# The first norm of a two-layer diffusion backbone: another order of fetches, a weight block split in halves, and context rows between the units of the latent rows

## The chip, the cores and the metric

The kernel runs on one core of one Trainium2 chip. The metric is the device time of one launch in microseconds. The median of three runs of the kernel before is 1847.76 us (1846.87 to 1848.14). The core's engines run side by side, each through its own list of instructions: TensorE (PE: matrix products; PEld is its weight load), VectorE (DVE), ScalarE (ACT), GpSimd (POOL) and SyncE (SP), which here only issues DMAs.

## The reference

Two layers work on 256 latent tokens `x` and 256 context tokens `ctx`, each 1024 wide, in fp32. Only the first sub-layer's entry matters here:

```python
mod_x = (jax.nn.silu(c) @ ada_w[layer] + ada_b[layer])[:, None, :]   # conditioning of the latent rows
mod_c = jax.nn.silu(c_ctx) @ ada_w[layer] + ada_b[layer]             # ... of the context rows
sh1x, sc1x, g1x, sh2x, sc2x, g2x = jnp.split(mod_x, 6, axis=-1)
...
hx = rmsnorm(x, norm_g[layer, 0]) * (1 + sc1x) + sh1x
hc = rmsnorm(ctx, norm_g[layer, 0]) * (1 + sc1c) + sh1c
z = h @ w_in                                                         # for hx and for hc, 1024 -> 1280
```

After it come Fourier mixing and windowed attention, a dense SwiGLU, and in the second layer differential attention and a mixture of eight expert SwiGLUs with two experts for each token.

## The kernel before

The 512 token rows are four tiles of 128: tiles 0 and 1 are `x`, tiles 2 and 3 are `ctx`, in the tensor `residual` (`RES`). All weights of the first stages pass through the six slots of `w_raw`, 1 MB each. `raw_order` lists the blocks in the order in which SP fetches them; block n goes into slot n mod 6 and waits until the block six places ahead has been used. A block is either a conditioning block ("ada": 128 rows of `ada_w`, eight of which make one group of 2048 columns) or a weight block ("w"). w0 and w1 are the upper and the lower half of the first 512 columns of `w_in`, w2 and w3 those of the next 512, and w4 is the rest. The first group of ada blocks (0 to 7) gives the shift and the scale of the first norm. SP also issues the `ctx` rows, right behind w1.

A weight is used as two parts: ACT writes `w_hi`, a copy in the rounded fp32 format (`hi_upto`, line 653), and DVE writes `w_lo`, the rest that the rounding left (`lo_upto`, line 1572). The normalised rows are split in the same way into `h_t` (line 678 on ACT, line 1625 on DVE). A product is three matmuls: hi by hi, hi by lo, lo by hi (`split3`).

The first norm runs as follows. ACT squares and sums the `x` rows (line 669), DVE makes the reciprocal root (`rstd`, lines 1581 to 1589), and ACT scales the rows into `xn` (line 688, output `work`). `norm_tr_stage` transposes them on TensorE, 16 transposes (line 1040) into four PSUM banks: four units u of two 128-column blocks each. `modulate` on DVE takes a unit out of PSUM with scale and shift (line 1636, two instructions), ACT copies it to the hi part of `h_t`, and `low(u)` on DVE makes the lo part, which releases TensorE. Stage 0 is `x`, stage 1 is `ctx`.

`linear` multiplies in streams: the first call has stream 0 (tiles 0 and 1) and stream 1 (tiles 2 and 3). Each stream runs kk from 0 to 7, with 2 tiles by 3 matmuls in each kk; kk 0 to 3 use w0, kk 4 to 7 use w1, and the pair kk = 2u, 2u+1 uses unit u. In stream 0, ahead of kk = `at`, the transposes of stage 1 are issued.

Every engine runs its list in the order in which the code is written; semaphores alone tie the lists together. Behind the first norm, all further work of the layer is released by such semaphores (`used`, `lo_done`, `ada_used`, `scores`), none by a time of its own.

Of the kernel before, what the change touches and what calls it, by code (L numbers as in the profile page):

```python
# [15 lines left out]
F32 = mybir.dt.float32  # L16
# [116 lines left out]
def backbone(nc, x, c, ctx_in, c_ctx, ada_w, ada_b, norm_g, mix_in_w, mix_out_w, win_sink, diff_qkv_w,  # L133
# [124 lines left out]
    def sem(name):  # L258
        return stack.enter_context(nc.semaphore(name))
# [7 lines left out]
    hi_done = sem("hi_done")  # L267
    lo_done = sem("lo_done")
    used = sem("used")

    x_in = sem("x_in")
    ctx_in_sem = sem("ctx_in_sem")
# [137 lines left out]
            return v.rearrange("p (k u n) -> p k u n", k=dims[0], u=2)[:, :, dims[3], :]  # L410
        return v.rearrange("p (k n) -> p k n", k=dims[0])

    raw_order = [("ada", a) for a in range(5)] + [("w", 0)] + [("ada", a) for a in range(5, 8)]
    raw_order += [("w", r) for r in range(1, 5)]
    raw_order += [("ada", a) for a in range(8, 28)] + [("w", 5), ("w", 6)]
    raw_order += [("ada", a) for a in range(28, 32)] + [("w", r) for r in range(7, B_DOUT)]
    raw_order += [("ada", a) for a in range(32, 44)] + [("w", B_DOUT), ("w", B_DOUT + 1)]
# [49 lines left out]
    def _(sp):  # L467
# [5 lines left out]
        for n, (kind, i) in enumerate(raw_order):  # L473
            if n >= RAW:
                was, j = raw_order[n - RAW]
                if was == "w":
                    sp.wait_ge(lo_done, j + 1)
                else:
                    sp.wait_ge(ada_used, j + 1)
            slot = n % RAW  # L480
            if kind == "ada":
                sp.dma_start(WRAW[:, slot, :], ada_block(i)).then_inc(landed[slot], 16)
                continue
            for src, dims, p0, pn in blocks[i]:
                sp.dma_start(slot_view(slot, dims, p0, pn), src).then_inc(landed[slot], 16)
            if i == 1:
                for t in range(XT):
                    sp.dma_start(RES[:, XT + t, :], ctx_in[0, t * P:(t + 1) * P, :]).then_inc(ctx_in_sem, 16)
            if i == 2:
                sp.dma_start(T2[:, 0:448], tables[:, T_TRI:T_TRI + 448]).then_inc(tab_in, 16)  # L490
                sp.dma_start(DFT, tables[:, T_DFT:T_DFT + 1280]).then_inc(tab_in, 16)
                sp.dma_start(SINK[:], win_sink.broadcast_to([P, 8])).then_inc(tab_in, 16)
                sp.dma_start(GSUB[:, 0:1], diff_subln_g.rearrange("a p -> p a")).then_inc(small_in, 16)
                sp.dma_start(RW[:], router_w[0].rearrange("(k p) e -> p k e", p=P)).then_inc(small_in, 16)
# [149 lines left out]
    def _(act):  # L644
        at = [0]

        def hi_upto(n):

            for b in range(at[0], min(n, B_MOE)):
                act.wait_ge(landed[slot_w[b]], land_w[b])  # L650
                if b >= SPL:
                    act.wait_ge(used, b - SPL + 1)
                act.activation(WHI[:, b % SPL, :], WRAW[:, slot_w[b], :], ACT.Copy).then_inc(hi_done, 1)  # L653
            at[0] = max(at[0], n)
# [9 lines left out]
        def square(src, junk, col):  # L664

            if squared[0]:
                act.wait_ge(sq_done, squared[0])
            squared[0] += 1
            act.activation(junk, src, ACT.Square, accum_out=SS[:, col:col + 1]).then_inc(sq_done, 1)

        def norm_hi(s, st, mid=None):

            for u in range(4):
                if u == 2 and mid:
                    mid()
                n = 8 * s + 4 * st + u
                act.wait_ge(tf_ready, n + 1)
                act.activation(HT[:, 0, 2 * u:2 * u + 2, 256 * st:256 * st + 256],
                               TF[s][:, n % 2, :].rearrange("p (k t) -> p k t", k=2), ACT.Copy).then_inc(ht_hi, 1)
# [50 lines left out]
            square(RES[:, t, :], JUNK0, 4 + t)  # L730
        sqrt(4, 2)
        xn(0, 1, range(XT))
        hi_upto(1)
        norm_hi(0, 0, lambda: hi_upto(2))
        act.wait_ge(ctx_in_sem, 32)
        for t in range(XT, TILES):
            square(RES[:, t, :], JUNK0, 4 + t)
        sqrt(6, 2)
        xn(0, 2, range(XT, TILES))
        hi_upto(SPL)  # L740
        norm_hi(0, 1)

        hi_upto(B_MIXIN + 2 + SPL)
        act.wait_ge(used, B_MIXIN + 2)
# [257 lines left out]
    def _(pe):  # L1002
# [41 lines left out]
        def linear(b, src, streams, banks, before=None, done=None, between=None,  # L1044
                   at=5, step=1):

            for i, tiles in enumerate(streams):
                for h in range(2):  # L1050
                    pe.wait_ge(lo_done, b + h + 1)
                    wh = WHI[:, (b + h) % SPL, :].rearrange("p (k n) -> p k n", k=4)
                    wl = WLO[:, (b + h) % SPL, :].rearrange("p (k n) -> p k n", k=4)
                    for k in range(4):
                        kk = 4 * h + k
                        if between and i == 0 and kk == at:
                            between()
                        if before:
                            before(i, kk)
                        for t in tiles:  # L1060
                            ins = split3([ps[:, banks + step * t, :]], src[:, 0, kk, t * P:(t + 1) * P],
                                         src[:, 1, kk, t * P:(t + 1) * P], [wh[:, k, :]], [wl[:, k, :]],
                                         kk == 0, kk == 7)
                    if i == len(streams) - 1:
                        ins.then_inc(used, 1)
                    elif h == 1 and done:
                        ins.then_inc(prod_done, 1)
# [17 lines left out]
        def wait_ht(s):  # L1085
            return lambda st, kk: pe.wait_ge(ht_lo, 8 * s + 4 * st + kk // 2 + 1)

        linear(B_MIXIN, HT, [(0, 1), (2, 3)], 0, before=wait_ht(0), between=lambda: norm_tr_stage(0, 1),
               at=7)
        linear(B_MIXIN + 2, HT, [range(4)], 4)  # L1090
        pe.wait_ge(f_copied, 1)
        b = B_MIXIN + 4
# [465 lines left out]
    def _(dve):  # L1558
# [32 lines left out]
        def wait_squares(n):  # L1591

            squared[0] += n
            dve.wait_ge(sq_done, squared[0])
# [4 lines left out]
            dve.wait_ge(bias_in[g % 2], 64 * (g // 2 + 1))  # L1599
            dve.tensor_tensor(MT[:, g % 2, :], ps[:, 7, :], MT[:, g % 2, :], ALU.add).then_inc(ada_out, 1)  # L1600

        def modulate(s, st, mid=None):

            if st == 0:
                if s == 0:
# [20 lines left out]
                                  HT[:, 0, 2 * u:2 * u + 2, cols].bitcast(F32), ALU.subtract).then_inc(ht_lo, 1)  # L1626

            for u in range(4):
                if u == 2 and mid:
                    mid()  # L1630
                n = 8 * s + 4 * st + u
                dve.wait_ge(norm_tr, n + 1)
                if n % 8 >= 2:
                    dve.wait_ge(ht_lo, n - 1)
                for k in range(2):
                    ins = dve.tensor_scalar(TF[s][:, n % 2, 256 * k:256 * k + 256],
                                            ps[:, UNIT_BANK[s][st][u], 256 * k:256 * k + 256],
                                            ACOL[:, st, 2 * u + k:2 * u + k + 1],
                                            COL[:, 16 * st + 2 * u + k:16 * st + 2 * u + k + 1], ALU.mult, ALU.add)
                ins.then_inc(tf_ready, 1)  # L1640
                if u:
                    low(u - 1)
            low(3)

        def gates(p, count):

# [68 lines left out]
        wait_squares(2)  # L1715
        rstd(4, 2, D)
        dve.sem_inc(rstd_ready, 1)
        lo_upto(1)
        ada_rows(0)
        modulate(0, 0, lambda: lo_upto(2))  # L1720
        wait_squares(2)
        rstd(6, 2, D)
        dve.sem_inc(rstd_ready, 1)
        lo_upto(SPL)
        modulate(0, 1)
        dve.wait_ge(tab_in, 48)
        lo_upto(B_MIXIN + 2 + SPL)
        dve.wait_ge(used, B_MIXIN + 4)
# [383 lines left out]
```

## Time and profile before

| | us |
|---|---|
| median of three runs | 1847.76 |
| the profiled execution: its time | 1846.64 |
| its span | 1844.5 |
| TensorE busy in the span | 1708.5 |
| VectorE busy | 474.6 |
| ScalarE busy | 386.5 |

The profile is one execution. Its span runs from the first to the last instruction on record; 2.1 us of the run's time lie around it. A row of the timeline gives start, duration, engine, line and operation, and in brackets how long the engine had been idle and what ended that. The granted clock of TensorE is 1.00 at its upper level (2.4 GHz) and 0.50 at its lower (1.2 GHz).

### The profile page before, as it was taken

The numbers are of one execution on the slowest core, as the hardware profiler recorded it, in microseconds if no ns is written. First come the engines' busy times: TensorE is split into PE (matmuls) and PEld (weight loads), VectorE is DVE, ScalarE is ACT, GpSimd is POOL, SyncE is SP. The second block draws the span as 40 slices with busy tenths as digits, with TensorE's granted clock in tenths as the row PEclk, the third lists the DMA queues.
The fourth block names the chain that finished last, engine by engine and source line by source line (L and its number), as shares of the span: only waits on it lengthen the run. The fifth ranks groups of instructions, "written<-read, shape, count | busy, mean of one in ns | idle before, by whom it ended". The sixth has DMA issues, their size and how long they took to land. (4 is left out here: it accounts for less than half of the span.)

```text
span 1844.5 us, 33189 instructions
## 1 busy us (share of the span) xinstructions
PE 1708.5 (93%) x14872; PEld 1005.1 (54%) x14872; DVE 474.6 (26%) x820; ACT 386.5 (21%) x670; POOL 35.0 (2%) x71
## 2 busy tenths in 40 slices
PE   5999889999999979997699999999999999999885
PEld 2755578888888768645534445345454354434221
DVE  3326464222233573274410010100100101011003
ACT  3226343222222432274200100000101001010000
POOL 1000100000000000001000000000000000000000
PEclk8999889999999989999699999999999999999998
DMA  9356732332234232087599999999999999999995
GB/s 366 135 183 206 258 99 72 111 92 92 92 110 129 74 114 92 24 274 290 198 355 368 366 359 369 385 366 365 361 371 380 363 369 376 366 383 409 409 411 209
DMA packets 141157, 477.32 MB, mean 259 GB/s; under 512 B 11168, under 2 KB 35096, under 8 KB 122576
## 3 DMA queue, kind: packets, MB, share of 16 engines
q1 hardware_dynamic: 137344, 467.64, 68.4%
q0 software_dynamic: 3664, 7.48, 1.2%
q8 instruction: 119, 1.95, 0.4%
q14 instruction: 30, 0.25, 0.0%
HBM read 473.96 MB, written 1.13 MB: 258 GB/s over the span
## 5 line engine op out<-in xcount | busy, mean ns | idle before, releaser
L1004 PE MATMUL ps<-w_hi,h_t 128*128 128x512 f32 (+1 forms) x960 | 298.1, 391 | 19.8 <-DVE h_t L1625 7.7
L1004 PE MATMUL ps<-w_moe,h_te 128*32 128x512 f32 (+1 forms) x3072 | 268.9, 502 | 8.7 <-DMA w_moe<-in_expert_in_w_dram 6.6
L1004 PE MATMUL ps<-h_t,w_hi 128*128 128x512 f32 (+1 forms) x768 | 222.5, 374 | 5.0 <-DVE h_t L1625 5.0
L1572 DVE TENSOR_TENSOR w_lo<-w_raw,w_hi 128x2048 fp32r<-128x2048 f32 x58 | 132.9, 2293 | 328.1 <-ACT w_hi L653 327.6
L1004 PEld LDWEIGHTS ps<-w_hi,h_t 128*128 128x128 f32 x960 | 182.9, 193 | 59.1 <-issue 8.2
L1004 PE MATMUL ps<-w_raw,h_te 128*32 128x256 f32 (+2 forms) x3200 | 201.3, 407 | 6.2 <-DMA w_raw<-in_expert_in_w_dram 6.2
L1004 PEld LDWEIGHTS ps<-w_moe,h_te 128*32 128x32 f32 x3072 | 97.1, 110 | 170.5 <-issue 126.2
L1004 PE MATMUL ps<-w_lo,h_t 128*128 128x512 f32 (+1 forms) x480 | 187.3, 390 | 0.0
L653 ACT ACTIVATE w_hi<-w_raw 128x2048 fp32r<-128x2048 f32 x58 | 111.0, 1917 | 322.8 <-PE ps L1004 312.9
L1004 PE MATMUL ps<-w_raw,work 128*32 128x512 f32 (+1 forms) x1760 | 155.0, 501 | 4.1 <-DMA w_raw<-in_expert_out_w_dram 4.1
L1004 PEld LDWEIGHTS ps<-h_t,w_hi 128*128 128x128 f32 x768 | 141.8, 191 | 30.5 <-issue 5.6
L1004 PEld LDWEIGHTS ps<-w_raw,h_te 128*32 128x32 f32 x3200 | 99.4, 110 | 104.5 <-issue 59.9
L1004 PE MATMUL ps<-h_t,w_lo 128*128 128x512 f32 (+1 forms) x384 | 143.5, 374 | 0.0
L2001 DVE TENSOR_TENSOR residual<-silu_g,ps 128x512 f32<-128x512 f32 (+1 forms) x24 | 14.9, 619 | 445.8 <-ACT silu_g L944 445.8
L1004 PE MATMUL ps<-work 128*32 128x512 f32 (+6 forms) x832 | 111.2, 469 | 9.0 <-ACT p L861 5.2
L943 ACT ACTIVATE silu_g<-ps 128x512 f32<-128x512 f32 (+1 forms) x24 | 13.1, 545 | 462.0 <-PE ps L1004 462.0
L1004 PEld LDWEIGHTS ps<-w_raw,work 128*32 128x32 f32 x1760 | 54.4, 110 | 94.8 <-issue 73.9
L1004 PEld LDWEIGHTS ps<-w_lo,h_t 128*128 128x128 f32 x480 | 92.6, 193 | 18.0
L1004 PEld LDWEIGHTS ps<-work 128*32 128x32 f32 (+3 forms) x832 | 46.6, 136 | 72.4 <-issue 56.6
L1004 PE MATMUL ps<-w_moe,work 128*32 128x512 f32 (+1 forms) x928 | 83.2, 506 | 3.0 <-DMA w_moe<-in_expert_out_w_dram 2.9
L1004 PE MATMUL ps<-work,h_te 128*32 128x512 f32 (+1 forms) x896 | 80.5, 503 | 1.0 <-ACT h_te L926 1.0
L1004 PEld LDWEIGHTS ps<-h_t,w_lo 128*128 128x128 f32 x384 | 73.4, 191 | 12.4
(249 smaller groups left out, 1190.9 us busy)
## 6 DMA issues: line engine op xcount, KB each, us to landing
w_moe<-in_expert_in_w_dram SPq DMA_DIRECT2D x110, 1024.0 KB, 7.3
w_raw<-in_expert_out_w_dram SPq DMA_DIRECT2D x62, 1024.0 KB, 7.3
w_raw<-in_expert_in_w_dram SPq DMA_DIRECT2D x50, 1024.0 KB, 8.1
w_raw<-in_ada_w_dram SPq DMA_DIRECT2D x48, 1024.0 KB, 5.0
w_moe<-in_expert_out_w_dram SPq DMA_DIRECT2D x34, 1024.0 KB, 7.4
work<-in_expert_in_w_dram SPq DMA_DIRECT2D x32, 1024.0 KB, 7.8
w_raw<-in_expert_in_w_dram SPq DMA_DIRECT2D x64, 512.0 KB, 5.6
w_raw<-in_ffn_in_w_dram SPq DMA_DIRECT2D x44, 512.0 KB, 4.9
```

The source lines that it names most:

```text
L653: act.activation(WHI[:, b % SPL, :], WRAW[:, slot_w[b], :], ACT.Copy).then_inc(hi_done, 1)
L943: act.activation(SIL[:, 0:h], ps[:, 0, 0:h], ACT.Silu)
L1004: return pe.matmul(out_, l, r, start=first, stop=last, skip_group_check=True)
L1572: dve.tensor_tensor(WLO[:, b % SPL, :], WRAW[:, slot_w[b], :], WHI[:, b % SPL, :].bitcast(F32), ALU.subtract).then_inc(lo_done, 1)
L2001: dve.tensor_tensor(ACTN[:, 0:h], SIL[:, 0:h], ps[:, 1, 0:h], ALU.mult)
```

## The change

- In `raw_order` all eight ada blocks of the first group stand ahead of w0; before, w0 stood behind the fifth. The `ctx` rows are issued behind w0 instead of behind w1.
- ACT converts w0 in two halves, each with a semaphore of its own. DVE subtracts the first half behind unit 0's scale and shift, the second behind unit 1's, and each unit's `low` now follows at once. The whole of w0 was done ahead of `modulate` before. w1 stands at unit 2, as before.
- The `ctx` rows' squares, root and scaling stand between units 1, 2 and 3 of the `x` rows, on ACT and DVE; before, they stood behind unit 3. Tile 3 is scaled on DVE, tile 2 on ACT. The conversion of w2 stands behind the `ctx` rows' modulation, not ahead of it.
- TensorE waits for the first half of w0 at kk 0, for the second at kk 2, and for unit 1's scale and shift ahead of tile 1's first matmul, which writes the bank that unit 1 was read from. The transposes of the `ctx` rows stand ahead of kk 6 instead of kk 7.

```diff
-    raw_order = [("ada", a) for a in range(5)] + [("w", 0)] + [("ada", a) for a in range(5, 8)]
-    raw_order += [("w", r) for r in range(1, 5)]
+    raw_order = [("ada", a) for a in range(8)] + [("w", r) for r in range(5)]
...
-            if i == 1:
+            if i == 0:
                 for t in range(XT):
                     sp.dma_start(RES[:, XT + t, :], ctx_in[0, t * P:(t + 1) * P, :]).then_inc(ctx_in_sem, 16)
...
         xn(0, 1, range(XT))
-        hi_upto(1)
-        norm_hi(0, 0, lambda: hi_upto(2))
-        act.wait_ge(ctx_in_sem, 32)
-        for t in range(XT, TILES):
-            square(RES[:, t, :], JUNK0, 4 + t)
-        sqrt(6, 2)
-        xn(0, 2, range(XT, TILES))
+        act.wait_ge(landed[slot_w[0]], land_w[0])
+        for h in range(2):
+            act.activation(WHI[:, 0, 1024 * h:1024 * h + 1024], WRAW[:, slot_w[0], 1024 * h:1024 * h + 1024],
+                           ACT.Copy).then_inc(hi_half if h == 0 else hi_done, 1)
+        at[0] = 1
+
+        def ctx_norm(u):
+            if u == 1:
+                act.wait_ge(ctx_in_sem, 32)
+                square(RES[:, 2, :], JUNK0, 6)
+            elif u == 2:
+                hi_upto(2)
+                square(RES[:, 3, :], JUNK0, 7)
+            elif u == 3:
+                sqrt(6, 2)
+                xn(0, 2, (2,))
+
+        norm_hi(0, 0, ctx_norm)
+        norm_hi(0, 1)
         hi_upto(SPL)
-        norm_hi(0, 1)
...
-                    pe.wait_ge(lo_done, b + h + 1)
+                    pe.wait_ge(lo_half, 1) if b + h == 0 else pe.wait_ge(lo_done, b + h + 1)
...
+                        if b + kk == 2:
+                            pe.wait_ge(lo_done, 1)
...
                         for t in tiles:
+                            if b + kk == 0 and t == 1:
+                                pe.wait_ge(tf_ready, 2)
...
-               at=7)
+               at=6)
...
-        lo_upto(1)
         ada_rows(0)
-        modulate(0, 0, lambda: lo_upto(2))
-        wait_squares(2)
-        rstd(6, 2, D)
-        dve.sem_inc(rstd_ready, 1)
+
+        def first_blocks(u):
+            if u < 2:
+                dve.wait_ge(hi_half if u == 0 else hi_done, 1)
+                part = slice(1024 * u, 1024 * u + 1024)
+                dve.tensor_tensor(WLO[:, 0, part], WRAW[:, slot_w[0], part], WHI[:, 0, part].bitcast(F32),
+                                  ALU.subtract).then_inc(lo_half if u == 0 else lo_done, 1)
+                at[0] = u
+            elif u == 2:
+                lo_upto(2)
+
+        def ctx_norm(u):
+            if u == 3:
+                wait_squares(2)
+                rstd(6, 2, D)
+                dve.sem_inc(rstd_ready, 1)
+                dve.tensor_scalar(XN[0][:, 3, :], RES[:, 3, :], RSTD[:, 7:8], None, ALU.mult).then_inc(xn_ready, 1)
+
+        modulate(0, 0, first_blocks, ctx_norm)
+        modulate(0, 1)
         lo_upto(SPL)
-        modulate(0, 1)
```

In `norm_hi` and `modulate` the function `ahead(u)` is called ahead of each unit, and in `modulate` `mid(u)` and then `low(u)` behind its scale and shift; without `mid`, as for stage 1, `low(u - 1)` follows unit u as before.

The SP queue at the start, before (`in_ada_w` are ada blocks, `in_mix_in_w` weight blocks):

```order
L472 DMA residual<-in_x_dram 128x1024 x2
L482 DMA w_raw<-in_ada_w_dram 128x2048 x5
L485 DMA w_raw<-in_mix_in_w_dram 128x4x512
L482 DMA w_raw<-in_ada_w_dram 128x2048 [waits ada_used] x3
L485 DMA w_raw<-in_mix_in_w_dram 128x4x512 [waits ada_used]
L488 DMA residual<-in_ctx_dram 128x1024 x2
L485 DMA w_raw<-in_mix_in_w_dram 128x4x512 [waits ada_used]
L490 DMA tables<-in_tables_dram 128x448
```

The same place of the SP queue now:

```order
L473 DMA residual<-in_x_dram 128x1024 x2
L483 DMA w_raw<-in_ada_w_dram 128x2048 x6
L483 DMA w_raw<-in_ada_w_dram 128x2048 [waits ada_used] x2
L486 DMA w_raw<-in_mix_in_w_dram 128x4x512 [waits ada_used]
L489 DMA residual<-in_ctx_dram 128x1024 x2
L486 DMA w_raw<-in_mix_in_w_dram 128x4x512 [waits ada_used] x2
L491 DMA tables<-in_tables_dram 128x448
```

w0 moved from the sixth place behind the `x` rows to the ninth, each of ada 5 to 7 one place ahead, the `ctx` rows one block ahead and w1 behind them.

VectorE from the first scale and shift of the `x` rows on, before (128x256 is half a unit, `w_lo` 128x2048 is block w1):

```order
L1636 TENSOR_SCALAR work<-ps,scale_cols,mod_cols 128x256 [waits norm_tr,dve_chain]
L1636 TENSOR_SCALAR work<-ps,scale_cols,mod_cols 128x256
L1636 TENSOR_SCALAR work<-ps,scale_cols,mod_cols 128x256 [waits norm_tr]
L1636 TENSOR_SCALAR work<-ps,scale_cols,mod_cols 128x256
L1625 TENSOR_TENSOR h_t<-work,h_t 128x2x256 [waits ht_hi]
L1572 TENSOR_TENSOR w_lo<-w_raw,w_hi 128x2048 [waits hi_done]
L1636 TENSOR_SCALAR work<-ps,scale_cols,mod_cols 128x256 [waits ht_lo,norm_tr]
L1636 TENSOR_SCALAR work<-ps,scale_cols,mod_cols 128x256
L1625 TENSOR_TENSOR h_t<-work,h_t 128x2x256 [waits ht_hi]
```

The same place of VectorE now:

```order
L1652 TENSOR_SCALAR work<-ps,scale_cols,mod_cols 128x256 [waits norm_tr,dve_chain]
L1652 TENSOR_SCALAR work<-ps,scale_cols,mod_cols 128x256
L1744 TENSOR_TENSOR w_lo<-w_raw,w_hi 128x1024 [waits hi_half]
L1641 TENSOR_TENSOR h_t<-work,h_t 128x2x256 [waits ht_hi]
L1652 TENSOR_SCALAR work<-ps,scale_cols,mod_cols 128x256 [waits norm_tr]
L1652 TENSOR_SCALAR work<-ps,scale_cols,mod_cols 128x256
L1744 TENSOR_TENSOR w_lo<-w_raw,w_hi 128x1024 [waits hi_done]
L1641 TENSOR_TENSOR h_t<-work,h_t 128x2x256 [waits ht_hi]
L1652 TENSOR_SCALAR work<-ps,scale_cols,mod_cols 128x256 [waits ht_lo,norm_tr]
L1652 TENSOR_SCALAR work<-ps,scale_cols,mod_cols 128x256
L1588 TENSOR_TENSOR w_lo<-w_raw,w_hi 128x2048 [waits hi_done]
L1641 TENSOR_TENSOR h_t<-work,h_t 128x2x256 [waits ht_hi]
```

The two halves of w0 came in between the units, and the first `low` no longer stands behind unit 1's scale and shift.

ScalarE from block w0 on, before (`work,sumsq<-residual` are the `ctx` rows' squares, `work<-residual,rstd` their scaling):

```order
L653 ACTIVATE w_hi<-w_raw 128x2048 [waits landed5]
L678 ACTIVATE h_t<-work 128x2x256 [waits tf_ready] x2
L653 ACTIVATE w_hi<-w_raw 128x2048 [waits landed3]
L678 ACTIVATE h_t<-work 128x2x256 [waits tf_ready] x2
L669 ACTIVATE work,sumsq<-residual 128x1024 [waits sq_done,ctx_in_sem]
L669 ACTIVATE work,sumsq<-residual 128x1024 [waits sq_done]
L662 ACTIVATE std<-meansq 128x2 [waits ms_ready]
L688 ACTIVATE work<-residual,rstd 128x1024 [waits rstd_ready]
L688 ACTIVATE work<-residual,rstd 128x1024
L653 ACTIVATE w_hi<-w_raw 128x2048 [waits landed4]
```

The same place of ScalarE now:

```order
L736 ACTIVATE w_hi<-w_raw 128x1024 [waits landed2]
L736 ACTIVATE w_hi<-w_raw 128x1024
L679 ACTIVATE h_t<-work 128x2x256 [waits tf_ready]
L670 ACTIVATE work,sumsq<-residual 128x1024 [waits sq_done,ctx_in_sem]
L679 ACTIVATE h_t<-work 128x2x256 [waits tf_ready]
L654 ACTIVATE w_hi<-w_raw 128x2048 [waits landed3]
L670 ACTIVATE work,sumsq<-residual 128x1024 [waits sq_done]
L679 ACTIVATE h_t<-work 128x2x256 [waits tf_ready]
L663 ACTIVATE std<-meansq 128x2 [waits ms_ready]
L689 ACTIVATE work<-residual,rstd 128x1024 [waits rstd_ready]
L679 ACTIVATE h_t<-work 128x2x256 [waits tf_ready] x5
L654 ACTIVATE w_hi<-w_raw 128x2048 [waits landed4]
```

The squares moved ahead of units 1 and 2, root and scaling ahead of unit 3, and w2's conversion behind the last unit of the `ctx` rows.

## Rows read from the trace of the kernel before

**Rows 1.** The page, busy time of the engines and share of the span.

```profile
PE 1708.5 (93%) x14872; PEld 1005.1 (54%) x14872; DVE 474.6 (26%) x820; ACT 386.5 (21%) x670; POOL 35.0 (2%) x71
```

**Rows 2.** TensorE's timeline up to 33 us: start, duration, operation, idle before.

```profile
22.18 2.94 PE L1040 MATMUL ps<-ident,work 128*128 128x128 f32 x16
...
27.98 1.07 PE L1004 MATMUL ps<-w_raw,cond_stationary 128*32 128x512 f32 x8 [1.42 <-DMA w_raw<-in_ada_w_dram]
30.51 1.06 PE L1004 MATMUL ps<-w_raw,cond_stationary 128*32 128x512 f32 x8 [1.47 <-DMA w_raw<-in_ada_w_dram]
```

**Rows 3.** TensorE's timeline from 36 to 57 us.

```profile
36.75 0.77 PE L1004 MATMUL ps<-w_hi,h_t 128*128 128x512 f32 x1 [3.70 <-DVE h_t L1625]
37.31 0.63 PE L1004 MATMUL ps<-w_lo,h_t 128*128 128x512 f32 x1
...
38.59 0.63 PE L1004 MATMUL ps<-w_lo,h_t 128*128 128x512 f32 x1
...
50.13 1.97 PE L1040 MATMUL ps<-ident,work 128*128 128x128 f32 x16 [0.67 <-ACT work L688]
...
56.77 0.47 PE L1004 MATMUL ps<-w_hi,h_t 128*128 128x512 f32 x1 [3.28 <-DVE h_t L1625]
```

**Rows 4.** VectorE's timeline from 34 to 56 us.

```profile
34.10 1.90 DVE L1636 TENSOR_SCALAR work<-ps,scale_cols,mod_cols 128x256 f32<-128x256 f32 x4
35.92 0.68 DVE L1625 TENSOR_TENSOR h_t<-work,h_t 128x512 fp32r<-128x512 f32 x1
38.50 2.29 DVE L1572 TENSOR_TENSOR w_lo<-w_raw,w_hi 128x2048 fp32r<-128x2048 f32 x1 [1.90 <-ACT w_hi L653]
40.71 0.99 DVE L1636 TENSOR_SCALAR work<-ps,scale_cols,mod_cols 128x256 f32<-128x256 f32 x2
41.62 0.68 DVE L1625 TENSOR_TENSOR h_t<-work,h_t 128x512 fp32r<-128x512 f32 x1
42.41 0.99 DVE L1636 TENSOR_SCALAR work<-ps,scale_cols,mod_cols 128x256 f32<-128x256 f32 x2
...
46.33 0.17 DVE L1581 TENSOR_SCALAR meansq<-sumsq 128x2 f32<-128x2 f32 x1 [1.53 <-ACT work L669]
...
51.92 2.29 DVE L1572 TENSOR_TENSOR w_lo<-w_raw,w_hi 128x2048 fp32r<-128x2048 f32 x1 [4.14 <-ACT w_hi L653]
54.13 1.90 DVE L1636 TENSOR_SCALAR work<-ps,scale_cols,mod_cols 128x256 f32<-128x256 f32 x4
```

**Rows 5.** ScalarE's timeline from 22 to 69 us.

```profile
22.98 1.91 ACT L653 ACTIVATE w_hi<-w_raw 128x2048 fp32r<-128x2048 f32 x1 [8.21 <-DMA w_raw<-in_mix_in_w_dram]
...
47.88 2.19 ACT L688 ACTIVATE work<-residual,rstd 128x1024 f32<-128x1024 f32 x2 [1.08 <-DVEq L1723]
...
68.03 1.92 ACT L653 ACTIVATE w_hi<-w_raw 128x2048 fp32r<-128x2048 f32 x1 [3.52 <-PE ps L1004]
```

**Rows 6.** DMA issues at 19.81 (w1) and 20.23 us (ctx): us to landing.

```profile
w_raw<-in_mix_in_w_dram SPq DMA_DIRECT2D x1, 1024.0 KB, 13.4
...
residual<-in_ctx_dram SPq DMA_DIRECT2D x2, 512.0 KB, 14.6
```

**Rows 7.** Windows of TensorE: length, busy, granted clock, DMA share, GB/s.

```profile
20.00:30.00 10.00, 6.94 (x40) 0.79 1.02 414
...
34.40:36.70 2.30, 0.00 (x0) 0.51 1.05 391
36.70:41.10 4.40, 4.35 (x10) 0.50 1.10 331
```

**Rows 8.** VectorE's groups by form, whole span: busy us, mean ns.

```profile
L1678 DVE TENSOR_SCALAR work<-residual,rstd 128x1024 f32<-128x1024 f32 x4 | 3.0, 754 | 0.6 <-DVE rstd L1589 0.3
...
L1650 DVE TENSOR_TENSOR work<-work 128x1024 f32<-128x1024 f32 x5 | 6.1, 1219 | 0.1
```

**Rows 9.** TensorE's waits, 60 to 850 us, the longest: us, times, longest.

```profile
PE ps L1031 <- ACT work L688: 8.6, 2, 4.3
```

**Rows 10.** SP's own waits, 800 to 900 us, where the expert fetches (L509) begin.

```profile
SPq L509 <- DVE w_lo L1572: 18.2, 2, 17.3
```

More of the change, by code:

```diff
@@ L269, in backbone @@
     used = sem("used")
+    hi_half = sem("hi_half")
+    lo_half = sem("lo_half")
     x_in = sem("x_in")
@@ L669, in square, with norm_hi @@
             act.activation(junk, src, ACT.Square, accum_out=SS[:, col:col + 1]).then_inc(sq_done, 1)
-        def norm_hi(s, st, mid=None):
+        def norm_hi(s, st, ahead=None):
             for u in range(4):
-                if u == 2 and mid:
-                    mid()
+                if ahead:
+                    ahead(u)
                 n = 8 * s + 4 * st + u
@@ L1600, in ada_rows, with modulate @@
             dve.tensor_tensor(MT[:, g % 2, :], ps[:, 7, :], MT[:, g % 2, :], ALU.add).then_inc(ada_out, 1)
-        def modulate(s, st, mid=None):
+        def modulate(s, st, mid=None, ahead=None):
             if st == 0:
@@ L1628, in modulate @@
             for u in range(4):
-                if u == 2 and mid:
-                    mid()
+                if ahead:
+                    ahead(u)
                 n = 8 * s + 4 * st + u
@@ L1640, in modulate @@
                 ins.then_inc(tf_ready, 1)
-                if u:
+                if mid:
+                    mid(u)
+                    low(u)
+                elif u:
                     low(u - 1)
-            low(3)
+            if not mid:
+                low(3)
         def gates(p, count):
```

## The prediction

> **What bounds the kernel now.** The page comes first: TensorE is busy 93% of the span, VectorE and ScalarE about a quarter each [rows 1]. So a gain has to come from time in which TensorE stands still or runs slowly, and I go on to TensorE's timeline around the change. The reader is to see three things there. At the start TensorE eats one conditioning block each time that one lands, the last two at 27.98 and 30.51, 2.53 us apart [rows 2]; the DMA engines are saturated then (share 1.02 from 20 to 30 us) [rows 7]. From the last block a chain runs over all engines to the first scale and shift at 34.10 and the first product at 36.75, which waited 3.70 us for VectorE [rows 3, 4]. And stream 0 is cut: TensorE starts the ctx transposes at 50.13 and waits again, 3.28 us, until stream 1 can start at 56.77 [rows 3].
>
> VectorE's and ScalarE's timelines say why. The ctx rows' sums reach VectorE only at 46.33; w2's subtraction then stands at 51.92, behind ScalarE's scaling of the rows and its conversion of w2, and ctx modulation starts only at 54.13 [rows 4, 5]. From 56.77 on TensorE runs without a gap to the end of stream 1: the conversion of w4, which waits for that, starts at 68.03 [rows 5], so 48 matmuls take 11.2 us, 0.233 us each at the full clock.
>
> I therefore take as the term of the sum when stream 1 starts. Behind it, TensorE's waits from 60 to 850 us name ScalarE and VectorE only, the longest being 8.6 us [rows 9], and the expert fetches that fill the rest of the kernel are released by w_lo and TensorE [rows 10]. A shift at 57 us should reach the end whole.
>
> **Part 1: the order of fetches.** The same bytes come in the same queue, so places are exchanged. Ada 5 takes w0's place, each later ada block is one place ahead, and ada 7 is used at 27.98 instead of 30.51. The transposes that start at 22.18 last 2.94 us, so TensorE is free for ada 5 at 25.1 [rows 2]; this hides nothing of the gain. The chain from there to the first scale and shift keeps its 3.59 us (34.10 less 30.51), as nothing else stands on VectorE there: 31.57, **2.53 us earlier**.
>
> w0 takes ada 7's place and lands at about 30.5. The ctx rows follow, 1 MB together, at about 33.1, and w1 behind them. Before, w1 landed at 19.81 + 13.4 = 33.2 and ctx at 20.72 + 14.6 = 35.3 (the second of its two issues stands about 0.5 us behind 20.23) [rows 6]; I take 35.8 for w1 now, two places of 2.5 to 2.7 us behind w0. The bounds for w0 are ada 7's place, 30.5, and the end of the next place, 33.2.
>
> The Trainium skill speaks against the exchange ("DMA: Bandwidth & Descriptors", section on queues, rings and completion order): transfers issued by one engine need not complete in the order of their issue. By it w0 could share the engines with the ctx rows and come with them, which is the first rival below. The two conditioning blocks in rows 2 came one after the other, a whole block's time apart, so I keep the order.
>
> **Part 2: w0 in halves.** No row shows a half conversion. On ScalarE 1024 columns cost between 0.95 us (half of 1.91) and 1.10 (half of the two scalings' 2.19) [rows 5]; I take 1.05. On VectorE it is between 1.15 (half of 2.29) and 1.22 for the same shape [rows 4, 8]; with the overlap of 0.08 by which a successor starts early (38.50 + 2.29 against 40.71), I take 1.14 to the next start. The first half is ready on ScalarE at 31.6, and VectorE asks for it at 32.5.
>
> **Part 3: VectorE's chain.** Steps from rows 4: scale and shift of a unit to `low` 0.91 (40.71 to 41.62), `low` to the next unit 0.79 (41.62 to 42.41), all of w1 2.21.
> - Unit 0 at 31.57, half at 32.48, `low` at 33.62. Before, `low` at 35.92 let TensorE start at 36.75, 0.83 later; now 34.45.
> - Unit 1 at 34.41, half at 35.32, `low` at 36.46.
> - Unit 2 at 37.25, w1 at 38.16, `low` at 40.37. ScalarE takes w1 at 36.1, behind unit 1's copy and after the landing, and is done at 38.0, so VectorE just does not wait.
> - The root: from 46.33 to the scaling on ScalarE at 47.88 are 1.55 us [rows 4, 5], so 41.16 to 42.7. Tile 3's scaling on VectorE costs 0.75 [rows 8], tile 2's on ScalarE 1.10 beside it: the rows are ready at 43.8.
> - Unit 3 at 43.4. Here nothing covers ScalarE's copy: `low` follows 1.82 later, as 34.10 to 35.92, at 45.2, and ends at 45.9.
> - Ctx modulation starts at 46.0 instead of 54.13. From there to TensorE it was 2.64 us (56.77 less 54.13): **48.6**.
>
> The new waits sit in queues that run in order. VectorE behind `hi_half`, `sq_done` or `std_ready` holds every later unit; ScalarE behind ctx or w1 holds the copies that release VectorE; TensorE behind `tf_ready` holds all of stream 0. By the times above none of them comes last: tile 1's first matmul asks at 35.7, and unit 1 is out of PSUM at 35.4.
>
> **Part 4: TensorE.** It starts at 34.45 and has 36 matmuls up to kk 5, the transposes, and 12 more. At the low clock three take 1.28 us (37.31 to 38.59), 0.427 each [rows 3]. Before, the clock was at 0.51 already while TensorE stood idle, and it stayed at 0.50 for 4.40 us of work [rows 7]. Taking 4.4 again: 10.3 matmuls slow, 25.7 at 0.233 = 6.0, together to 44.8; transposes 1.97 [rows 3] to 46.8; 12 at 0.233 = 2.8 to **49.6**. That is later than VectorE's 48.6, so TensorE decides, and stream 1 starts 56.77 - 49.6 = **7.2 us earlier**. The wait at 56.77 is not all that goes; the gap ahead of the ctx transposes goes with it. What is late next is TensorE's own 36 matmuls and their clock.
>
> Bounds: if the clock is never low, VectorE's 48.6 decides and the gain is 8.1. If it is low for the whole 6.7 us that it was before (34.4 to 41.1, idle and busy together) [rows 7], 15.7 matmuls are slow, stream 1 starts at 50.7, and 6.1 is left.
>
> The Trainium skill ("TensorE: Matmul & The Clock Gate", Part 1) has the activity watch free-running against the kernel, so that the rise falls elsewhere in other runs; by it one trace's 4.4 us is no constant, and the sum would stand anywhere between the two bounds just named. One trace cannot show this.
>
> **Part 5: w2 behind the ctx rows.** VectorE ends them 6.7 us after 46.0; w2 is converted by about 54.4 on ScalarE and 56.6 on VectorE. TensorE asks for it at the end of stream 1, 49.6 + 11.2 = 60.8. Cover 4.2 us; if it were gone, the excess would count whole. w3 and w4 still wait for stream 1's blocks and keep their distance.
>
> **Sum.** 7.2 us off the profiled execution's 1846.64 is 1839.4 (its span, 1844.5, becomes 1837.3). The median stands 1.1 higher, at 1847.76: **1840.6**. The likeliest case's own range, with both bounds and 0.7 us for the spread of the three runs, is 1839.0 to 1842.4.
>
> **Rivals.**
> 1. w0 lands late, with the ctx rows at 33.2. ScalarE's first half ends at 34.25 instead of being ready for VectorE at 32.48, so the chain slips 1.8 us, and TensorE starts at 36.25: a gain of about 5.4, 1842.4. For it: w0 comes behind eight conditioning blocks on saturated engines. Against: their regular steps. If w1 is the late one, it is the same size or less, since only kk 4 on waits for it.
> 2. The gain is given back later: something behind 60 us holds its time, as a transfer or the clock's next falls. 0 to 3 us remain, 1846.3 in the middle. For it: the expert phase runs on saturated fetches. Against: those fetches start by events that move too [rows 10].
> 3. Slower: the clock stays low. TensorE starts earlier but meets waits in stream 0, and if the clock does not rise, 36 matmuls end at 49.8, slow transposes (2.94 [rows 2]) at 52.8, the last 12 at 57.9. Stream 1 then starts 1.1 us later than before; at the low clock it too takes 20.5 us instead of 11.2, and the kernel is 10.4 slower, 1858.2. Each us of low clock beyond 41.1 costs 0.194/0.427 = 0.45 us, so it decides from a rise at about 55 us on, and passes 0.2% at 63. Against: the clock rose after 4.4 us of work before, and the waits that I find are short.
> 4. The change does not do what it says: the ctx rows land so late that their squares still hold up unit 1 and the units behind it. They can be 1 us late for nothing. At the old 35.3 ScalarE's copy of unit 1 ends 1.1 us late, and with TensorE's slack of half a us on it some 6.5 are left, 1841.3: near the forecast.
>
> **Chances.** The forecast 0.70, rival 1 0.10, rival 2 0.10, rival 3 0.04 and rival 4 0.06. About 0.2% (3.7 us) is what a measurement of this kernel can tell from no change. The forecast, rivals 1 and 4 lie beyond it; of rival 2 nearly all lies within; of rival 3 one half lies beyond it on the other side. That is 0.86 faster, 0.12 same and 0.02 slower; I move a little to the sides for what I have not seen: 0.84, 0.12, 0.04. The range that leaves out no more than 0.2 takes in the forecast's own, rivals 1 and 4 and part of 2: 1838.4 to 1844.4.
>
> **What would show it.** In the changed kernel's profile: the last conditioning block used at about 28.0; the first scale and shift at 31.6; TensorE's first product at 34.4 to 34.6 and no wait above 1 us in stream 0; the ctx transposes at 44 to 46; ctx modulation at 46; stream 1 at 48.6 to 50.7 with no idle time behind it; w4's conversion at about 61; and the same distance, 7 us, between the two kernels at the first expert fetch and at the end. It is wrong if VectorE waits for `hi_half` or w1 (the landing), if stream 1 starts beyond 52 (the clock), or if the distance shrinks behind 60 us.

## The result and the profile after

The changed kernel takes 1837.76 us (median of four runs, 1836.22 to 1839.1), the kernel before beside it 1847.95 (four runs, 1846.87 to 1850.06): a ratio of 0.9943 (95% interval 0.9926 to 0.996). That is 10.2 us faster, where 7.2 were forecast, and 0.6 us below the lower end of the range. The profiled execution took 1838.83 us, its span 1836.8 instead of 1844.5. TensorE's share of the span is as it was [rows 1]:

```profile
PE 1706.4 (93%) x14872; PEld 1002.8 (55%) x14872; DVE 474.9 (26%) x822; ACT 384.9 (21%) x670; POOL 34.8 (2%) x71
```

TensorE's timeline of the changed kernel, at the places of [rows 2, 3] (start, duration, operation, idle before):

```profile
28.06 1.07 PE L1016 MATMUL ps<-w_raw,cond_stationary 128*32 128x512 f32 x8 [1.44 <-DMA w_raw<-in_ada_w_dram]
...
29.94 1.12 PE L1098 MATMUL ps<-ident,mod_buf 128*128 128x128 f32 x4 [0.66 <-DVE mod_buf L1616]
34.99 0.77 PE L1016 MATMUL ps<-w_hi,h_t 128*128 128x512 f32 x1 [3.93 <-DVE h_t L1641]
...
45.52 1.91 PE L1052 MATMUL ps<-ident,work 128*128 128x128 f32 x16
47.18 0.48 PE L1016 MATMUL ps<-w_hi,h_t 128*128 128x512 f32 x1
...
49.77 0.62 PE L1016 MATMUL ps<-w_hi,h_t 128*128 128x512 f32 x2
```

The last conditioning block is used at 28.06 instead of 30.51. The rows from 45.52 on have no bracket: TensorE goes from stream 0 into the ctx transposes and on into stream 1 (at about 50.0, within the last row) without a wait. The two waits of 0.67 and 3.28 us of [rows 3] are gone.

VectorE's timeline, beside [rows 4]:

```profile
32.11 1.00 DVE L1652 TENSOR_SCALAR work<-ps,scale_cols,mod_cols 128x256 f32<-128x256 f32 x2
33.02 1.22 DVE L1744 TENSOR_TENSOR w_lo<-w_raw,w_hi 128x1024 fp32r<-128x1024 f32 x1
34.16 0.68 DVE L1641 TENSOR_TENSOR h_t<-work,h_t 128x512 fp32r<-128x512 f32 x1
...
46.15 1.90 DVE L1652 TENSOR_SCALAR work<-ps,scale_cols,mod_cols 128x256 f32<-128x256 f32 x4 [0.40 <-PE ps L1052]
...
53.98 2.29 DVE L1588 TENSOR_TENSOR w_lo<-w_raw,w_hi 128x2048 fp32r<-128x2048 f32 x1 [1.12 <-ACT w_hi L654]
```

Half a block now takes 1.22 us ahead of the first `low`, which starts 2.05 us behind the first scale and shift (1.82 before, without the half). Ctx modulation starts at 46.15 instead of 54.13 and waits 0.40 us for the transposes, so TensorE decides there. w2 (53.98) is behind it.

ScalarE's timeline, beside [rows 5]:

```profile
30.74 2.00 ACT L736 ACTIVATE w_hi<-w_raw 128x1024 fp32r<-128x1024 f32 x2 [16.28 <-DMA w_raw<-in_mix_in_w_dram]
...
36.32 1.90 ACT L654 ACTIVATE w_hi<-w_raw 128x2048 fp32r<-128x2048 f32 x1
...
61.14 1.92 ACT L654 ACTIVATE w_hi<-w_raw 128x2048 fp32r<-128x2048 f32 x1 [3.52 <-PE ps L1016]
```

w0 landed at 30.7 and the conversion of w1 did not wait for its landing. The conversion of w4, which waits for the end of stream 1, comes at 61.14 instead of 68.03: 6.9 us earlier.

Windows of TensorE, as [rows 7] (length, busy, granted clock, DMA share, GB/s):

```profile
35.00:39.40 4.40, 4.40 (x11) 0.50 1.07 374
39.40:41.00 1.60, 1.60 (x8) 0.87 1.12 287
...
54.00:58.00 4.00, 4.00 (x20) 1.00 0.25 47
58.00:62.00 4.00, 4.00 (x19) 1.00 0.82 272
```

The clock stayed at 0.50 for some 4.8 us of TensorE's work: the whole first window and about 0.4 us of the second, whose mean is 0.87. The forecast took 4.4. So the chain at the start did what was forecast, and some 3 us more were won than it explains.

### The profile page after: what moved, and what is told of

Same layout as the page of the kernel before. It is cut to its first block and busy times, and to the rows that moved or that the text cites. A ratio compares the mean times of both kernels' runs of the same rounds, so it can differ in the third digit from the quotient of the medians.

```text
span 1836.8 us, 33194 instructions
## 1 busy us (share of the span) xinstructions
PE 1706.4 (93%) x14872; PEld 1002.8 (55%) x14872; DVE 474.9 (26%) x822; ACT 384.9 (21%) x670; POOL 34.8 (2%) x71
## 3 DMA queue, kind: packets, MB, share of 16 engines
HBM read 473.96 MB, written 1.13 MB: 259 GB/s over the span
## 5 line engine op out<-in xcount | busy, mean ns | idle before, releaser
L955 ACT ACTIVATE silu_g<-ps 128x512 f32<-128x512 f32 (+1 forms) x24 | 13.1, 544 | 462.0 <-PE ps L1016 462.0
```

The source lines that it names most:

```text
L955: act.activation(SIL[:, 0:h], ps[:, 0, 0:h], ACT.Silu)
```

## The experiments

All runs were on the same two kernels or on edits of them. The traces are read at three points: the first copy out of PSUM behind stream 1 (C), the load of the root's table at the next norm (N), and the end of the span.

| kernel | C, us | N, us | C to N | N to the end | median, us |
|---|---|---|---|---|---|
| before | 69.86 | 244.50 | 174.64 | 1600.0 | 1847.95 |
| before_again | 73.65 | 245.85 | 172.20 | 1601.35 | 1849.17 |
| before_third | 69.64 | 244.26 | 174.62 | 1600.64 | one run |
| before_fourth | 69.78 | 244.44 | 174.66 | 1600.86 | one run |
| after | 62.96 | 236.06 | 173.10 | 1600.74 | 1837.76 |
| after_again | 63.55 | 235.76 | 172.21 | 1600.44 | 1838.33 |
| after_third | 62.01 | 235.01 | 173.00 | 1600.19 | 1837.84 |
| order_alone | 74.88 | 249.50 | 174.62 | 1599.5 | 1851.25 |
| units_alone | 64.97 | 238.09 | 173.12 | 1599.61 | 1840.03 |
| ctx_late | 68.91 | 241.85 | 172.94 | 1600.95 | 1845.01 |
| before_fed | 70.01 | 244.70 | 174.69 | 1600.7 | 1847.33 |
| before_fed2 | 70.72 | 242.12 | 171.40 | 1601.48 | 1846.09 |
| warm | 61.20 | 235.97 | 174.77 | 1601.53 | 1838.2 |
| warm2 | 61.38 | 234.47 | 173.09 | 1603.43 | 1837.63 |

**The two kernels once more.** No edit; the question is what of the 10.2 us stays when both are measured and traced again.

> The changed kernel again, without an edit, timed against the kernel before on one chip. Measured so far: 10.2 us less by the medians of four runs each, 7.8 us less by the two profiled executions, 6.9 us by the start of w4's conversion in the two traces. Theory A (a fixed shift, and the clock's lot): the change shifts everything behind stream 1 by 6.9 us in every execution; the rest is where TensorE's clock falls and rises later, which differs between executions of one and the same kernel. Then single runs scatter over 2 to 4 us, the time follows the mean granted clock of the run, the gain over five rounds lies between 6 and 9 us, and the low stretches of this trace lie elsewhere than in the first trace of the same kernel. Theory B (something further on also gains): the gain stays at 10 to 11 us, and at the last fetch of mix_out_w and of diff_qkv_w the distance to the kernel before is 8.5 us again.

> The kernel before again, without an edit. Theory A: its low stretches beyond 60 us lie elsewhere than in its first trace, so the distances between the two traces of the same kernel are already 1 to 3 us at some stage; ratio to itself 1.000, with an interval of about 0.1%. Theory B: the two traces of the same kernel agree within 0.5 us at every stage.

After again: 1838.33, ratio 0.9943 (0.9929 to 0.9956) against 21 runs of before at 1848.66. Before again: 1849.17, ratio 1.0002 (0.9993 to 1.0011). The result holds, and with 10.3 us by the medians it lies beyond the 6 to 9 us of theory A; by the number alone theory B stands. But the second trace of before is another than the first, as theory A said: its copy C comes 3.8 us later. Its windows of TensorE, and TensorE's row at stream 1:

```profile
54.00:58.00 4.00, 0.73 (x4) 0.86 0.44 123
58.00:62.00 4.00, 4.00 (x10) 0.50 0.35 145
62.00:66.00 4.00, 4.00 (x16) 0.79 0.00 0
```

```profile
57.85 0.76 PE L1004 MATMUL ps<-w_hi,h_t 128*128 128x512 f32 x1 [3.27 <-DVE h_t L1625]
```

The wait is the one of [rows 3], 3.27 us instead of 3.28. But here the clock fell to its lower level during it, and stream 1 ran its first part at 0.50. Of the 3.8 us 1.1 come from earlier (first product at 37.84 instead of 36.75; the last two conditioning blocks ran at the low clock here and took 1.9 us each instead of 1.1), the other 2.7 from this fall.

**Each part alone.** `order_alone` is the kernel before with the new order of fetches, `units_alone` the changed kernel with the old one:

```diff
 # order_alone, against before
-    raw_order = [("ada", a) for a in range(5)] + [("w", 0)] + [("ada", a) for a in range(5, 8)]
-    raw_order += [("w", r) for r in range(1, 5)]
+    raw_order = [("ada", a) for a in range(8)] + [("w", r) for r in range(5)]
-            if i == 1:
+            if i == 0:
 # units_alone, against after: the same lines the other way round
```

> Only the order of fetches is changed (all eight conditioning blocks ahead of w0, ctx behind w0); w0 stays whole and ahead of the modulation, the ctx rows behind unit 3. My account: w0 lands at 30.6, ScalarE has it at 32.6, VectorE at 35.0 and only then adds the bias of the conditioning rows, so the first scale and shift comes at 37.4 instead of 34.10, TensorE's first product at 40.0, stream 1 at 60: 3.3 us slower, 1851. Rival: the earlier conditioning rows are worth their 2.5 us by themselves: 1845.4.

> All of the change but the order of fetches: w0 behind the fifth conditioning block, ctx behind w1. My account: the first scale and shift stays at 34.1 to 34.6, then the chain of the changed kernel, 2.5 us later than there: stream 1 at 52.4, 4.4 us less than before, 1843.4. Rival: w0's early landing was not needed and the order is worth nothing beside the units: 6.9 us less, 1840.9.

`order_alone` took 1851.25, ratio 1.0015 (1.0005 to 1.0024): 2.6 us slower by the medians (0.9 to 4.4 by the ratio). `units_alone` took 1840.03, ratio 0.9959 (0.9944 to 0.9974): 8.6 us faster by the medians, 7.6 by the ratio (4.8 to 10.4), where 4.4 was expected; by the number alone its rival, 1840.9, is nearer. Its one trace speaks for the account: C is 4.8 us ahead of 69.76, the mean of before, third and fourth. The rest of its gain lies behind C and is taken up below. VectorE of `order_alone` shows why the order by itself costs:

```profile
32.66 2.29 DVE L1571 TENSOR_TENSOR w_lo<-w_raw,w_hi 128x2048 fp32r<-128x2048 f32 x1 [21.18 <-ACT w_hi L652]
34.87 0.68 DVE L1599 TENSOR_TENSOR mod_buf<-ps,mod_buf 128x512 f32<-128x512 f32 x1
...
37.78 1.90 DVE L1635 TENSOR_SCALAR work<-ps,scale_cols,mod_cols 128x256 f32<-128x256 f32 x4
```

With the old code all of w0 stands in VectorE's list ahead of the conditioning rows. When w0 comes last, they wait for it: the first scale and shift is at 37.78, 3.68 behind that of [rows 4]. Taken out of this place, in halves, no engine waits for the late w0. So the fetch order adds some 2 us only with the split (C of `units_alone` is 2.1 behind the mean of the changed kernel's three; the times say 1.7 by the medians and 3.0 by the ratios, with intervals that overlap); alone it costs 2.6.

The trace of `order_alone` has the fall at stream 1 too. Behind the same wait of 3.28 us the first matmul, at 60.44, takes 0.77 us, and the clock is 0.74 in this window:

```profile
58.00:62.00 4.00, 1.56 (x4) 0.74 0.76 262
```

Of the 5.1 us by which its C is behind 69.76, 3.8 are the later chain and 1.4 are this fall.

**The ctx rows put back.** `ctx_late` keeps the order and the halves, but puts the squares, the root, the scaling and w2's conversion back behind unit 3, and the transposes ahead of kk 7:

```diff
-            if u == 1:
-                act.wait_ge(ctx_in_sem, 32)
-                square(RES[:, 2, :], JUNK0, 6)
...
-        norm_hi(0, 1)
+        act.wait_ge(ctx_in_sem, 32)
+        for t in range(XT, TILES):
+            square(RES[:, t, :], JUNK0, 4 + t)
+        sqrt(6, 2)
+        xn(0, 2, range(XT, TILES))
         hi_upto(SPL)
+        norm_hi(0, 1)
...
-               at=6)
+               at=7)
```

> The changed kernel with the ctx rows' norm back behind unit 3, w2's conversion ahead of their modulation and the transposes ahead of kk 7; the order of fetches and the halves of w0 stay. My account: ctx sums end at 45.3, rows scaled at 49.1, w2 subtracted at 53.3, stream 1 at 55.9 instead of 56.8, so 0.9 us earlier than in the first trace of the kernel before; the gap and what the clock loses in it stay: 1847 to 1848. Rival: the order and the halves carry half of the gain, 1843.

1845.01, ratio 0.9984 (0.9974 to 0.9993): 3.0 us faster by the ratio (1.3 to 4.8), more than was expected (1847 to 1848). In the trace stream 1 starts as late as was expected (C at 68.91, 0.85 ahead of 69.76, the mean of before, third and fourth), although the first product, at 34.89, has its 1.9 us. TensorE's timeline:

```profile
49.20 3.43 PE L1050 MATMUL ps<-ident,work 128*128 128x128 f32 x16 [2.90 <-ACT work L689]
...
55.83 0.47 PE L1014 MATMUL ps<-w_hi,h_t 128*128 128x512 f32 x1 [1.80 <-DVE h_t L1639]
```

The gap returns as two waits, 2.90 and 1.80 us. (The transposes take 3.43 us at the low clock, where they took 1.97, but VectorE is at w2 until 53.2 and asks for them only then.) So most of the shift hangs on the ctx rows between the units. The further 2 us of this kernel lie between C and N, where the table shows 172.94. No run has the halves of w0 alone.

**Is it the clock?** `before_fed` gives TensorE twelve matmuls to do in the wait before stream 1; their result is overwritten.

```diff
+                        if i == 1 and b == B_MIXIN and kk == 0:
+                            for j in range(12):
+                                mm(ps[:, 2, :], src[:, 0, 7, 0:P],
+                                   WHI[:, 1, :].rearrange("p (k n) -> p k n", k=4)[:, 3, :], True, True)
```

> The kernel before, with twelve matmuls whose result is overwritten put into TensorE's queue ahead of stream 1: they fill 2.7 of the 3.3 us in which it waits for the ctx rows (53.5 to 56.8). Nothing is removed, and nothing starts earlier by its data. Theory A (the clock falls in that gap in most executions, at 2.7 us each time, as in the second trace of the kernel before, where stream 1 began at 0.50): faster by 1.5 to 2.7 us, about 1846.5, and stream 1 begins at a clock of 1.00 in the trace. Theory B (the missing 3 us are saved work further on): no change, 1848.7.

1847.33, ratio 0.9997 (0.9987 to 1.0007): inconclusive, as the interval holds no change as well as 2.4 us. The one trace has the full clock at stream 1, as three of four of the unfilled kernel have too.

> The kernel before once more, for its trace. Theory A: stream 1 begins at a low clock again or not, and w4's conversion comes at 71.8 (with the fall) or at 68 to 69 (without). Theory B: it lies within half a us of the first trace's 68.0.

> The kernel before, for a fourth trace. Theory A: it loses 2.7 us at stream 1 or 1.6 us at the begin of attention (from the first exponentials' sink column to the next unit's: 10.7 us with the fall, 9.1 without). Theory B: neither.

The two further traces of before run stream 1 at the full clock after the same wait; at C they stand within 0.3 us of the first trace (theory B, in the expectation of `before_third`). Here is `before_third`, TensorE's row and its window:

```profile
56.56 0.47 PE L1004 MATMUL ps<-w_hi,h_t 128*128 128x512 f32 x1 [3.28 <-DVE h_t L1625]
```

```profile
58.00:62.00 4.00, 4.00 (x19) 1.00 0.07 29
```

But they lose time further on: from C to N they take 174.6, as the first trace does, and `before_again` 172.2. The place is the begin of attention. First trace of before, windows and TensorE's row:

```profile
138.00:141.00 3.00, 1.31 (x4) 0.88 0.02 4
141.00:144.00 3.00, 3.00 (x18) 0.55 0.00 0
```

```profile
139.69 1.55 PE L1004 MATMUL ps<-work 64*128 64x512 f32 x4 [1.74 <-ACT sink_exp L780]
```

The same place in the changed kernel:

```profile
130.00:133.00 3.00, 1.26 (x8) 1.00 0.03 6
133.00:136.00 3.00, 3.00 (x24) 1.00 0.00 0
```

```profile
132.79 1.13 PE L1016 MATMUL ps<-work 64*128 64x512 f32 x4 [1.74 <-ACT sink_exp L792]
```

Both wait 1.74 us for the same instruction of ScalarE, with TensorE busy for less than half of the 3 us. Before, the clock is at 0.55 behind it and the four matmuls take 1.55 us; after, it is at 1.00 and they take 1.13. In the table, each trace with this fall has 174.6 to 174.8 us from C to N (before, third, fourth, `order_alone`, `before_fed`, `warm`), each without it 171.4 to 173.1. Two of the latter, `before_again` and `after_again` (172.2), also worked less at the low clock near 200 us, ahead of the next norm. The other four without fillers in attention have a mean of 173.0, the six with the fall 174.7, so a fall here costs about 1.6 us.

`before_fed2` is `before_fed` with four more matmuls ahead of the wait in attention, again without use:

```diff
         scores0(0)
         scores0(1)
+        for j in range(4):
+            mm(ps[:, 4, 0:256], DFT[:, 1024:1152], DFT[:, 0:256], True, True)
```

> The kernel before with idle matmuls (their result is overwritten) in two gaps of TensorE: twelve ahead of stream 1, as in before_fed, and four of 256 columns behind the first two scores, where TensorE waits 1.7 us for ScalarE (138.0 to 139.7). Theory A (the missing 3 us are the clock's falls in these two gaps): with both gone the first trace's 1846.6 would be 1845.0, so about 1845 to 1845.5 where the kernel before has 1848.4, and the distance to the changed kernel shrinks to the shift of 6.9. Theory B (saved work further on): no change, 1848.4.

1846.09 against 1847.59, ratio 0.999 (0.9981 to 0.9999): 1.5 us faster by the medians, 1.85 by the ratio (0.2 to 3.5). Its windows at the two places:

```profile
54.00:58.00 4.00, 3.54 (x16) 1.00 0.46 127
58.00:62.00 4.00, 4.00 (x19) 1.00 0.34 141
139.00:142.00 3.00, 2.99 (x15) 1.00 0.03 4
142.00:145.00 3.00, 3.00 (x23) 1.00 0.00 0
```

The clock stays up at both, and a kernel that does more work is faster. That the clock costs the kernel before time is thereby shown, though barely, as the interval nearly touches nothing; that it is all of the missing 3 us is not.

The traces say more. Three matmuls take 1.28 us at 0.50 [rows 3] and 0.68 at 1.00 (within stream 1), so about 47% of the time in which TensorE works at 0.50 is lost. From C to N the first trace of before has 9.6 us of idle time and 13.6 us of work at 0.50; the first of the changed kernel has 9.6 and 10.5. Without the idle time and 47% of that work, 158.6 us are left of 174.64 and of 173.10. In all twelve traces without fillers in attention it is 158.6 to 158.7 us. So no work is saved between C and N, and theory B fails: two traces differ there by the clock, and `after_again` also by 1.3 us more of idle time. From N to the end the same sum leaves 1473.7 to 1474.2 us in all seven traces of the two kernels.

**Can the changed kernel be made faster so?** `warm` gives TensorE eight matmuls ahead of the first product, `warm2` the four in attention as well:

```diff
 # warm, behind the release of the conditioning columns (ins.then_inc(row_tr, 1)); warm2 has the edit of before_fed2 too
+        for j in range(8):
+            mm(ps[:, 4, 0:P], ID[:], XN[0][:, 0, 0:P], True, True)
```

> The changed kernel with eight matmuls of 128 columns, whose result is overwritten, behind the column transposes: TensorE works through 1.7 to 3.4 of the 4 us in which it waits for the first unit (31.1 to 35.0). If the low clock over stream 0's first matmuls comes from that idle time, the clock rises earlier, stream 0 ends when VectorE allows it and stream 1 starts at 48.6 to 49.0 instead of 49.9: 0.9 to 1.3 us faster than the changed kernel, about 1837. If the start of stream 0 is slow for another reason, no change, 1838.

> The changed kernel with idle matmuls in two gaps: eight of 128 columns ahead of stream 0 as in warm, whose trace had stream 1 end 1.8 us earlier and lost 1.6 us again as attention began at the low clock, and four of 256 columns behind the first two scores. Theory A: both stay, 1836.6 where the changed kernel has 1838.3. Theory B: 1838.3.

> The changed kernel, for a third trace and for three more rounds. Theory A: no fall at stream 1 and none or rarely one at the begin of attention; 1838.3, 10 us less than the kernel before. Theory B: the same time, but with the two falls as often as before.

`warm` took 1838.2 (0.9949, 0.9935 to 0.9963), `warm2` 1837.63 (0.9945, 0.9932 to 0.9959), the changed kernel beside `warm2` 1837.84 (0.9951, 0.9936 to 0.9967): no difference from the changed kernel that can be told, where 0.9 to 1.3 us (`warm`) and 1.7 us (`warm2`, theory A) were expected. `warm`'s windows show why:

```profile
34.50:38.00 3.50, 3.43 (x14) 1.00 1.07 387
...
133.00:136.00 3.00, 3.00 (x18) 0.60 0.00 0
```

The first product ran at the full clock, and C came at 61.20, 1.76 ahead of the changed kernel's first trace. Then the clock fell in attention, and nearly all was lost (N at 235.97 against 236.06). With `warm2` the clock fell 0.9 us behind the first product (at 33.88) in spite of the same fillers, 0.61 on average from 33.9 to 38.0, and what it was ahead of the mean of the changed kernel's traces, 1.5 us at C and 1.1 at N, was gone at the end of the span (1837.9, against a mean of 1836.1). No version beats the changed kernel by more than the intervals.

## Why the prediction was right, and where it failed

- **Part 1, the order.** Right: last conditioning block 28.06 (said: 28.0), w0 landed at 30.7 (30.5), in ada 7's place. Rival 1 fails. The Trainium skill's rule in "DMA: Bandwidth & Descriptors", section "Queues, rings and completion order", that order of issue need not be order of completion, did not show here: w0 landed at 30.7, and ScalarE took the ctx rows at 33.7 and w1 at 36.3 without waiting for either.
- **Part 2, the halves.** Right: 2.00 us for two on ScalarE (2.10), 1.14 from half to next start on VectorE (1.14).
- **Part 3, VectorE.** The first scale and shift came at 32.11 instead of 31.57, since four small transposes ran at the low clock, 1.12 us (the third trace of after has 0.66 for them). That was made up by luck: from `low` to the next unit's turn VectorE took 0.60 us and not 0.79. So ctx modulation still started at 46.15 (46.0), and there it was TensorE's transposes that it waited for. Rival 4 fails.
- **Part 4, TensorE.** Right in kind, and in size partly by luck: the first product came at 34.99 (34.45), the clock was at 0.50 for 4.8 us of work (4.4), but from the start of the transposes to the next product it took 1.66 us (1.97), so that stream 1 started at 50.0 (49.6). In the second and third trace the low clock lasted 3.4 and 4.4 us of work. By C, the three like traces of before have a mean of 69.76 and the three of after 62.84: **6.9 us** for the 7.2 forecast. Rival 3 fails.
- **Part 5, w2.** Right: subtracted by 56.3 (56.6), no gap in stream 1.
- **"A shift at 57 us should reach the end whole."** Right: from N to the end it is 1600.7 on average before and 1600.5 after. Rival 2, the loss further on, fails; what lay further on was a gain.
- **The sum: this step failed.** It took 7.2 us off one profiled execution, put down 0.7 us for the spread of three runs, and so took that trace's clock for the clock of every execution. The clock's later falls have no term in it; rival 2 has them, but only as what takes the gain back. That trace's clock is not every execution's. Over four traces of before and three of after, C is 7.9 us earlier by the means (70.73 and 62.84): 6.9 for the shift and 1.0 because one of four traces, `before_again`, came 3.9 us late, 2.7 of it by the fall at stream 1. From C to N before takes 174.03 on average and after 172.77: 1.3 more, from the fall in attention in three of four. With 0.25 behind N that is 9.4 us for the spans. The medians say 10.2, 10.3 and 9.75; the rest of at most 0.9 lies within their intervals (8.1 to 13.1 us for the second), and the four traced executions of before were faster than most: 1847.5 us on average, where its 57 runs beside the other kernels have 1848.3.

What the profile before did hold: the wait of 3.28 us before stream 1 [rows 3] was counted as time only, with the clock behind it read as full because one trace had it so; and the low clock in attention (0.55 from 141 to 144 us) stood in that trace, but the prediction has windows of the start alone [rows 7]. The Trainium skill's "TensorE: Matmul & The Clock Gate", Part 1, has the watch on activity free-running against the kernel; the traces agree in so far as the same wait is followed by 0.50 in one and 1.00 in three. The prediction used that rule for the rise at the start and not for the falls.

What stays open: why none of the three traces of after falls in attention, where the wait is the same 1.74 us. `warm`, which is 1.8 us earlier there, does fall; `units_alone` and `ctx_late`, one trace each, do not. With the edited kernels it is five of six traces that are built on before and one of six that are built on the changed kernel. That may be chance, or hang on when the wait comes; no run settles it. So the 6.9 us are shown by traces and by the parts, and the 2.5 us by which the spans differ beyond them are the clock's but for 0.25 us behind N. That the change keeps the clock from falling is not shown.

## What to carry to other kernels

A wait of TensorE has two prices: its length, and a fall of the clock that may follow in some executions. A sum made on one trace counts the first and takes the second as that trace has it; look for waits that are followed by the low clock in one trace of several, and give the range their price (here 2.7 and 1.6 us). And a reordered fetch helps only when what waits for the postponed block has left the in-order list of the engine that the others need: alone it cost 2.6 us here, with the split it brought about 2.

## What was not expected of the hardware

- Executions of one kernel differ by 3.8 us at 70 us (69.86 and 73.65), with the same waits in them; what differs is the clock, at the conditioning blocks and at stream 1. Behind the wait of 3.27 to 3.28 us ahead of stream 1 it fell in two of the five traces that have it (`before_again` and `order_alone`).
- A wait of 1.74 us, behind a stretch with little work for TensorE, was followed by the fall in six of the twelve traces that have it; the two traces with fillers there have neither the wait nor the fall.
- Work without use made a kernel faster (`before_fed2`), but filling the gaps of the changed kernel gave back as much elsewhere as it brought at the start, in the one trace of each.
